# Squares for RMSNorm: GpSimd adds pairs of square tables, TensorE sums five tables over the partitions in place of eight

**Profile.** One profiled execution on the slowest core, in us unless ns is written; L12 is line 12 of the kernel. 1 busy time (PEld: TensorE's weight loads), 2 busy tenths in 40 slices (PEclk: granted clock), 3 DMA queues, 4 the chain that ended last, 5 costly groups with the idle time before them and its releaser, 6 DMA issues.

```text
span 429.3 us, 7632 instructions; the slowest of 8 cores (427.5 to 429.3 us)
## 1 busy us (share of the span) xinstructions
PE 414.3 (97%) x2915; PEld 359.9 (84%) x2915; DVE 337.4 (79%) x536; ACT 270.0 (63%) x474; POOL 22.2 (5%) x46
## 2 busy tenths in 40 slices
PE   7999999999999999999999999998999999999983
PEld 3769999999998889999999888776778888888773
DVE  3955987696898895538779995778999999998785
ACT  4763685983131375430247898784999678868784
POOL 1000100422000053000000000000000000000000
PEclk9999999999999999999999999999999999999989
DMA  7996671212122115254244999897999999999911
GB/s 229 319 249 217 125 173 50 69 19 63 50 95 102 50 57 194 64 184 134 83 158 149 321 317 349 259 269 236 302 318 316 350 340 331 315 329 349 333 45 49
DMA packets 24227, 85.40 MB, mean 199 GB/s; under 512 B 2784, under 2 KB 3072, under 8 KB 23936
## 3 DMA queue, kind: packets, MB, share of 16 engines
q1 hardware_dynamic: 21312, 76.39, 54.3%
q10 hardware_dynamic: 2096, 5.92, 4.6%
q0 software_dynamic: 784, 2.62, 3.3%
HBM read 83.85 MB, written 0.54 MB: 197 GB/s over the span
## 4 chain that ended last, share of the span: by engine, by line
PE 80%; DVE 9%; ACT 5%; issue 2%; DVEq 1%; DMA 1%; ACTq 1%; SPq 0%
PE acc L1799 16%; PE acc L1553 15%; PE six L1553 9%; PE six L1799 9%; PE acc L1542 6%; PE six L1620 5%; PE six L1542 4%; PE acc L1549 2%; DVE w L655 2%; PE six L1686 2%; PE six L1644 1%; DMA raw<-blocks 1%; ACT w L651 1%; PE six L1560 1%; PE six L1627 1%
## 5 line engine op out<-in xcount | busy, mean ns | idle before, releaser
L651 ACT ACTIVATE w<-raw 128x1024 fp32r<-128x1024 f32 x63 | 64.5, 1054 | 30.1 <-PE acc L1553 9.9
L655 DVE TENSOR_TENSOR w<-raw,w 128x1024 fp32r<-128x1024 f32 x63 | 75.0, 1220 | 7.0 <-ACT w L651 6.8
L655 DVE TENSOR_TENSOR wl<-raw,wl 128x1024 fp32r<-128x1024 f32 x54 | 63.3, 1220 | 3.1 <-ACT wl L651 3.0
L1553 PE MATMUL acc<-h_new,w 128*128 128x320 f32 x376 | 61.9, 313 | 0.0
L1553 PEld LDWEIGHTS acc<-h_new,w 128*128 128x128 f32 x376 | 56.0, 188 | 0.1
L651 ACT ACTIVATE wl<-raw 128x1024 fp32r<-128x1024 f32 x54 | 53.6, 1054 | 1.0 <-DMA raw<-blocks 0.8
L1799 PE MATMUL acc<-wl,hT 128*128 128x512 f32 (+1 forms) x204 | 48.4, 389 | 2.4 <-DVE hT L1451 2.1
L1799 PEld LDWEIGHTS acc<-wl,hT 128*128 128x128 f32 x204 | 37.3, 189 | 11.1 <-DVE hT L1451 2.7
L1169 DVE SCALAR_TENSOR_TENSOR kvb<-convin,params,kvb 128x1024 f32<-128x1024 f32 x24 | 30.8, 1285 | 1.9 <-issue 0.2
L821 ACT ACT_TABLE_LOAD x19 | 24.4, 1283 | 9.6 <-PE six L1676 6.1
L1553 PE MATMUL six<-h_new,w 128*128 128x320 f32 x184 | 29.3, 309 | 0.0
(11 more groups left out here) (274 smaller groups left out, 741.8 us busy)
## 6 DMA issues: line engine op xcount, KB each, us to landing
raw<-blocks SPq DMA_DIRECT2D x133, 512.0 KB, 8.9
x_sb<-x_t SPq DMA_DIRECT2D x8, 512.0 KB, 10.8
bias<-bias ACTq DMA_DIRECT2D x4, 640.0 KB, 8.7
aT_all<-masks ACTq DMA_DIRECT2D x1, 2048.0 KB, 16.5
aT_all<-gc_rows POOLq DMA_DIRECT2D x1, 2048.0 KB, 14.8
raw_own<-blocks SPq DMA_DIRECT2D x3, 512.0 KB, 3.2
Lc<-aT_all POOLq DMA_DIRECT2D x16, 32.0 KB, 2.0
x_res<-x_own ACTq DMA_DIRECT2D x1, 512.0 KB, 5.8
```

What stands on the lines that cost most here:

```text
L651: nc.scalar.activation(w_part(n, 0), raw_block(n), ACT.Copy).then_inc(hi_made, 1)
L655: nc.vector.tensor_tensor(w_part(n, 1), raw_block(n), w_part(n, 0).bitcast(f32), ALU.subtract).then_inc(lo_made, 1)
L1553: last = mm(bank_of(j)[:, :job.width], w_part(n, a)[:, part * P:(part + 1) * P], h, start=(first and a + b == 0), stop=(end and a == 1))
```

**Timings so far.**

- times, three runs: 433.44, 431.98, 480.46 us (median 433.44)
- the profiled execution, its own time: 431.43 us
- its span, the slowest core: 429.3 us (cores 427.5 to 429.3)
- granted TensorE clock, by core: 0.994 to 0.998
- busy: PE, PEld: 414.3 us (97%), 359.9 us
- busy: DVE, ACT, POOL: 337.4 us (79%), 270.0 us (63%), 22.2 us (5%)
- chain that ended last: PE 80%, DVE 9%, ACT 5%, issue 2%

**Computes.**

```python
def rmsnorm(x, g):
    xf = x.astype(jnp.float32)
    y = xf * lax.rsqrt(jnp.mean(xf * xf, axis=-1, keepdims=True) + EPS)
    return (y * g.astype(jnp.float32)).astype(x.dtype)
...
    for i in range(DEPTH):
        h = rmsnorm(x, g_mix[i])
        proj = h @ w_in[i]
...
        # chunked attention, gated delta rule, merge, SwiGLU, per-layer embedding
    return rmsnorm(x, g_final)
```

**Modification.** GpSimd adds `sq[2n]` into `sq[2n + 1]` for n = 0, 1, 2, each as soon as both are made. TensorE sums the tables 1, 3, 6, 7 and 5 over the partitions: table 1 in the turn of part 4, table 3 in that of part 6, and 6, 7 and 5 after the loop.

```diff
+        PAIRED_SQUARES = 3
...
             last.then_inc(row_made, 1)
+            for n in range(PAIRED_SQUARES):
+                pool.drain()
+                pool.wait_ge(sq_act, n + 1)
+                pool.wait_ge(sq_dve, n + 1)
+                g.tensor_tensor(sq[2 * n + 1][:, :], sq[2 * n + 1][:, :], sq[2 * n][:, :], ALU.add).then_inc(sq_pairs, 1)
             for step in range(ATTENTION0):
...
+            SUM_ORDER = (1, 3, 6, 7, 5)
+
             def add_sums(k):
 
-                by_dve = sum(1 for n in SQUARES_BY_DVE if n <= k)
-                if k in SQUARES_BY_DVE:
-                    pe.wait_ge(sq_dve, by_dve)
+                if k < 2 * PAIRED_SQUARES:
+                    pe.wait_ge(sq_pairs, k // 2 + 1)
                 else:
-                    pe.wait_ge(sq_act, k + 1 - by_dve)
+                    pe.wait_ge(sq_act, k + 1 - PAIRED_SQUARES)
                 for q in range(4):
                     last = mm(pair_b[quarter(q), 0:QUARTER], first_ones[:, :], sq[k][:, q * QUARTER:(q + 1) * QUARTER],
-                              start=(k == 0), stop=(k == KT - 1))
-                if k == KT - 1:
+                              start=(k == SUM_ORDER[0]), stop=(k == SUM_ORDER[-1]))
+                if k == SUM_ORDER[-1]:
                     last.then_inc(sum_ready, 1)
...
                 last = gates(k)
-                if k:
-                    add_sums(k - 1)
-            add_sums(KT - 1)
+                if k in (4, 6):
+                    add_sums(SUM_ORDER[k // 2 - 2])
+            for k in SUM_ORDER[2:]:
+                add_sums(k)
             last.then_inc(g8_ready, 1)
```

More of the change, by code:

```diff
@@ L615, in hybrid_block @@
             "hi_made lo_made multiplied emptied_dve emptied_act")
-        h_hi_made, h_lo_made, sq_act, sq_dve, sum_ready, rs_made, wide_ready, rstd_made, rows_made, cols_ready, cols_read = sems(
-            "h_hi_made h_lo_made sq_act sq_dve sum_ready rs_made wide_ready rstd_made rows_made cols_ready cols_read")
+        h_hi_made, h_lo_made, sq_act, sq_dve, sq_pairs, sum_ready, rs_made, wide_ready, rstd_made, rows_made, cols_ready, cols_read = sems(
+            "h_hi_made h_lo_made sq_act sq_dve sq_pairs sum_ready rs_made wide_ready rstd_made rows_made cols_ready cols_read")
         wg_made, g8_ready, ones_made, row_made = sems("wg_made g8_ready ones_made row_made")
```

**Effect.** Slower: a run takes 0.56% more time than it did.

The changed kernel took 435.06 us (median of 6 runs) beside 432.55 us of the kernel before (6 runs): ratio 1.0056, 95% interval 1.0029 to 1.0082. One run of each was slow (480.46 us before; 476.27 after, with the cores of one die at a lower granted clock), and such runs are left out of all ratios and mean spans. The changed kernel is slower by about 2.4 us, well inside 2%, but clear of the noise. A gain of up to 1.3 us had been forecast, and the time lies above the range of 430.3 to 434.3. The profiled execution took 434.71 us; its spans are 431.4 to 432.9 us by core, with granted clocks of 0.992 to 0.998.

What follows compares the result with a forecast made beforehand. TensorE was taken to bound the stretch from about 10 us; three sums fewer save 3 x 0.43 = 1.3 us, less perhaps half a microsecond for VectorE, leaving 0.7 to 1.3. Expected 432.3 us, between 430.3 and 434.3.

Steps and rivals of the forecast that it cites:

- A gain of up to 1.3 us: Whole kernel: 0.7 to 1.3 us left if VectorE is slowed; 0.3% of the kernel, and a later stage may swallow some.
- TensorE bounds this stage: From about 10 us the chain of waits runs over TensorE from part to part without a gap.
- a sum is 0.43 us of it: On TensorE's path the sum of one table takes 0.43 us, two in a row 0.86.
- the additions wouldn't be late: GpSimd's additions, estimated at 3 to 5 us each, fit; the last has some 7.5 us before its table is summed.
- an addition might slow VectorE by a third: At part 2's remainder, ready at 14.58 us and wanted at 14.59, the first addition could cost half a microsecond of gain.
- the 1.3 us of TensorE: Three of eight tables fewer to sum, 3 x 0.43 = 1.3 us off the path; 1/rms and the projection come earlier.
- three sums stand behind the loop in place of one: After the loop three sums remain in place of one, at unchanged cost each, already in the 1.3 us count.
- The way to a slower kernel that was named: GpSimd needs 8 us and more per addition, TensorE waits for the third, 1/rms some 3 us late, time near 436 us.

**Why the prediction was wrong.**

The main cause: GpSimd's addition of two tables of 1024 columns and a VectorE instruction that reads two tensors in SBUF shut each other out: the one that begins second waits for the other's end. Three additions made three of VectorE's remainders (`h_new`, a part of gain times x less its rounded copy) take 3.0 us in place of 0.88 (on core 1: beside an addition from 13.88 to 16.49 us, a remainder from 14.17 to 17.18). TensorE stood waiting for them 1.40, 1.30 and 0.88 us, and the first stage came out 3.6 us longer (24.0 us in place of 20.4, from the first matmul on a remainder to the first work behind the last sum, mean of the cores). The span of the kernel, as the mean of its eight cores over the runs, grew by about as much, from 428.4 to 431.9 us. The additions alone, beside the eight sums of the kernel before, gave a time of 1.0053 of the kernel before (1.0026 to 1.0081); the whole change 1.0056 (1.0029 to 1.0082).

The steps of the prediction, one by one:

- That TensorE bounds this stage, and that a sum is 0.43 us of it: right for the kernel before. With five sums and no additions (the squares of parts 0, 2 and 4 left out) the stage had a median of 19.1 us in place of 20.4, and the kernel took 430.92 us beside 432.61, ratio 0.9956 (0.9929 to 0.9983).
- That the additions wouldn't be late: right. They took 2.6 us each, below the estimate of 3 to 5, and were done microseconds before TensorE summed their tables.
- That an addition might slow VectorE by a third, at a price of half a microsecond: this is the step that failed, by its size. The place was right, part 2's remainder, ready at 14.58 us before and wanted at 14.59. But the remainder took 3.4 times its 0.88 us. One addition of 2.4 us (alone) kept VectorE for 2.1 us, and there were three such meetings, at parts 2, 4 and 6, not one: 3 x 2.1 = 6.4 us on an engine that had been busy 15.61 of the 20 us from 10 to 30, and 9.59 of the first ten. As the next addition starts when VectorE ends its square, it meets the same kind of instruction each time. With five sums the additions made the difference between a stage of 19.4 and one of 24.0 us (means of the cores): 4.6 us, where the prediction had half a microsecond.
- From that follows what the sum missed altogether: once VectorE sets the pace, the 1.3 us of TensorE aren't on the path. The kernel with additions and eight sums had a stage of 23.3 us and the one with additions and five 24.0, no shorter. Gain and loss don't add up; the loss replaces the gain. That three sums stand behind the loop in place of one was counted as free. It is free where TensorE sets the pace, but not here: behind the last remainder that TensorE waited for, the changed kernel has four sums and took 5.67 us to the end of the stage (core 1); the one with additions and eight sums has three there and took 5.22 us.
- The way to a slower kernel that was named, additions of 8 us that TensorE waits for, wasn't the one. Nothing waited for GpSimd's result. TensorE waited for VectorE. That the 436 us named for it lie near the 435.06 measured is chance.

The trace of the kernel before had the evidence for this. GpSimd's copies of 256 columns had a mean of 701 ns, which was scaled up as the speed of the engine. But the three of that line took 390, 390 and 1320 ns on every core, and the long one stood beside VectorE's instructions of two tensors (timeline of the kernel before, core 1; start us, us, engine, line, instruction; first GpSimd, then VectorE):

```profile
153.75 0.39 POOL L808 COPY T<-Tc 32x256 f32<-32x256 f32 x1
...
158.69 1.32 POOL L808 COPY T<-Tc 32x256 f32<-32x256 f32 x1
```

```profile
153.87 1.72 DVE L1323 COPY aT_all<-TTc 32x256 f32<-32x256 f32 x4
155.75 4.00 DVE L1169 SCALAR_TENSOR_TENSOR kvb<-convin,params,kvb 128x1024 f32<-128x1024 f32 x3 [0.16 <-issue]
```

Beside VectorE's copies (one tensor read) GpSimd's copy took 0.39 us. The one begun at 158.69 us lasted to 160.01, until VectorE's third instruction of two tensors was done (155.75 + 4.00 = 159.75). Read so, it suggests that one engine waits for the end of the other's instruction, and a spread of 390 to 1320 ns for the same copy is the sign to look for.

The Trainium skill states this, in SBUF — State Buffer, section "SBUF: two separate sides": VectorE and GpSimd have a pair of ports in common, and it is "an exclusive lock, not a bandwidth split", taken, by whichever begins first, by a VectorE operation with two SBUF inputs or a GpSimd operation that reads SBUF, and held for the whole instruction. The traces agree: the VectorE instruction that began 0.24 us ahead of the first addition kept its 0.61 us, and the one begun behind it ended 0.69 us after it; and with the additions cut into quarters of 256 columns, four VectorE instructions in a row, of 0.61 to 1.22 us alone, each got about 0.5 us longer (h_new 1.36 in place of 0.88, the square 1.76 in place of 1.22), which is one wait for a quarter and not a share of bandwidth.

What is ruled out: the new order of the sums by itself (five sums without the additions were faster), and a cost of GpSimd's work wherever it stands (three additions of the same size, begun after VectorE's last remainder, gave a time of 0.9992 of the kernel before, 0.9960 to 1.0025). Not tried: the whole change with the additions at a better place. Such a place has to be early enough too: in the run with the late additions they ended at 34.33 us on core 1, too late for TensorE to sum their results in place of the tables.

**What to carry to other kernels.**

Work given to GpSimd beside a busy VectorE isn't free, even if its result is never waited for: count each GpSimd instruction that reads SBUF as time taken from VectorE's instructions of two tensors, here 2.1 us for each addition of 1024 columns. Then ask whether VectorE still keeps up; if it doesn't, what was saved on TensorE is worth nothing. Where an addition must be placed, place it where VectorE idles or makes what isn't needed yet (here the eight sums with three additions beside them took 0.9992 of the time of the kernel before when the additions came late, in place of 1.0053), or cut it up so that the waits are small enough to hide in slack (with the additions in quarters the stage was 21.8 us long in place of 24.0; that is still 1.4 us more than without the change).

**What the runs showed of the hardware.**

- The exclusion works both ways. With the additions begun only behind VectorE's last remainder, two of them took 3.10 and 3.09 us beside VectorE's instructions of two tensors and 1024 columns, against 2.40 us of the first, mostly beside an idle VectorE; GpSimd waited for VectorE as VectorE for GpSimd.
- When both have work, they alternate instruction by instruction: with each addition cut into four, the quarters took 967 to 1326 ns each on core 1 and four of them 4.54 us, though four quarters alone should be near 2.4 us, an estimate from the whole addition.
- TensorE's clock: on core 1 of the kernel with five sums and no additions, x arrived late, and TensorE was busy for only 0.70 and 1.04 us of the windows 8 to 10 and 10 to 12 us. The granted clock was then 0.79 and 0.50 (1.2 GHz) and 0.85 in the three windows from 12 to 18 us, and its stage took 20.6 us in place of 19.1. A gap while waiting for the first input can cost as much as three sums fewer save. The rows (window, its length, then busy us of PE, PEld, DVE, ACT and POOL with the number of instructions, then the granted clock, the DMA share and GB/s):

```profile
8.00:10.00 2.00, 0.70 (x4) 0.12 (x2) 1.23 (x1) 0.26 (x1) 0.00 (x0) 1.00 1.18 338
10.00:12.00 2.00, 1.04 (x4) 0.36 (x4) 0.73 (x2) 1.48 (x3) 0.00 (x0) 1.00 0.82 264
12.00:14.00 2.00, 1.71 (x7) 1.45 (x8) 2.00 (x3) 2.00 (x4) 0.00 (x0) 0.79 1.03 354
14.00:16.00 2.00, 2.00 (x12) 0.86 (x11) 2.00 (x4) 2.00 (x5) 0.00 (x0) 0.50 0.98 336
16.00:18.00 2.00, 2.00 (x17) 1.59 (x16) 2.00 (x4) 2.00 (x4) 0.00 (x0) 0.85 1.02 369
```
